# A streaming encoder step with DeltaNet, band attention and experts: six edits to slots, norms, weight loads and engine orders

## The chip, the cores and the metric

The kernel runs on 1 core of one Trainium2 chip. The time is device microseconds of the slowest core, here of the only one. The engines are TensorE (PE, its weight loads PEld), VectorE (DVE), ScalarE (ACT), GpSimd (POOL) and SyncE (SP), which issues most transfers.

## The reference

One layer of an encoder over 1024 prompt rows and 32 sample rows, 1056 in all, with 1024 columns, in float32. Cut to what matters:

```
h    = x * (1 + scale1(c)) + shift1(c)
proj = h @ w_in                  # q, k, v, z, b, a of mixer A; q, k, v of mixer B; gates
yA   = gated DeltaNet            # causal conv of 4 taps, SiLU, l2norm of q and k,
                                 # chunks of 64 rows, a triangular solve, recurrence; 8 heads
yB   = chunk-band softmax attention        # own chunk + 8 before, 8 heads of 64, relative bias
m    = sigmoid(gA) * (yA @ W_upA) + sigmoid(gB) * (yB @ W_upB)
x    = LayerNorm(ALPHA * x + (1 + gate1(c)) * (m @ W_out))
h2   = x * (1 + scale2(c)) + shift2(c)
x    = LayerNorm(ALPHA * x + (1 + gate2(c)) * HierMoE(h2))   # top-1 of 4 groups, top-2 of its 4 experts
l2norm(x) = x * rsqrt(sum(x * x) + 1e-6)
```

The outputs are both streams, the new convolution rows, the new DeltaNet state and the new keys and values of mixer B.

## The kernel before, in words

The 1056 rows are nine tiles of 128 (the last has 32). The stages follow each other: entry (0 to 70 us in the profile), DeltaNet (70 to 803), attention (to 1077.5), merge (to 1410), residual (to 1565), dispatch (to 1588), the 16 experts (to 1900) and the last LayerNorm (to 1931). Each stage is a block of one program per engine; the programs meet by semaphores, and each engine executes its own in the order in which it is written. Full-precision products are three matmuls on a high and a low part of each operand: `split_matmul`, lines 142 to 144 of the profile.

**DeltaNet.** TensorE's program interleaves two streams. One is the projection: steps of three 352-column matmuls. The other is the preparation of a head (`prep`: norms of K and Q, transposes, the products and the triangular solve) and the recurrence of the head before it. The preparation is cut into slots, and `slot_steps(h, n)` tells how many projection steps stand before and behind slot n of head h. For h = -1, the preparation of the first head, there is no recurrence yet; its 60 steps are spread over the slots until they are used up. In `norms` TensorE sums squares over 128 partitions: the squares are the weights and a column of ones is the moving operand, so that each of the nine 128-column tiles gives one column of sums. ScalarE makes the squares (line 671), VectorE scales the sums (line 1090). Before the change each tile is taken in two halves of 64 columns. The stage called BT below is the group of 64x64 products in line 868 that takes RT as weights; ScalarE writes RT (line 706).

**Attention.** Four pairs of heads, p = 0 to 3. Each pair's projection weights are split into a high part, by ScalarE, and a low part, by `low(p, o)`: `w2[b][1] = w[b] - w2[b][0]`, 128x1024, eight subtractions in all. The low part of pair p + 2 is written while pair p is worked on, as soon as the last projection of pair p + 1 has been made (`pj_ready`), and it is used by the next pair's projections (`w_split`).

**Residual.** Tile by tile: y = m @ W_out on TensorE (`y_ready`), which needs `mix_low` of the tile; then VectorE's chain: y by the gate, plus ALPHA x, statistics, `mix_down(t + 2)` (the low part of the mix, two tiles ahead), `lift(t + 1)`, the normalisation, h2. ScalarE makes `mix_up(t + 2)` (the high part) and the root of the variance (`std_ready`), for which VectorE waits. TensorE transposes h2 (line 2000) and computes the router's 20 columns (`route`, line 2008: eight weight tiles of 128 columns by 20 moving columns).

**Dispatch and experts.** VectorE builds a placement matrix `spot`; TensorE multiplies it with the payload (line 2207) to get, for each slot of each expert, the row, its weight and where it goes. Again each weight tile is taken in two halves of 64 columns. SyncE meanwhile starts the weights of the first two experts (`FIRST_EXPERTS`). A ring holds four experts (RING). When the stage ends, SyncE issues the gate rows `gt` (two DMAs of 512 KB), waits until both gathers of x rows `g_in` are in, starts experts 2 and 3, and only then notes that experts have arrived (`arrived`), for which TensorE's first `psU` matmul (line 2493) waits. GpSimd gathers the rows and fills `ob`. VectorE waits for gt, scales it twice, and then copies half of the transposed rows into `xgT` (line 2580), which psU needs too. Behind that TensorE walks through 25 chunks of expert work.

## Time and profile before

| | |
|---|---|
| median of 3 runs | 1932.84 us (1927.7 to 1933.88) |
| the profiled execution's own time | 1932.84 us |
| its span | 1931.0 us |
| PE busy | 1737.3 us, 90% of the span |
| PEld busy | 1447.6 us, 75% |
| DVE busy | 977.2 us, 51% |
| ACT busy | 678.9 us, 35% |
| POOL busy | 119.4 us, 6% |
| mean granted TensorE clock | 0.953 |
| transfers | 219.80 MB, mean 114 GB/s |
| weights of one expert | 2048 KB (wgu) + 1024 KB (wdn), SyncE's queue |
| moved by GpSimd's queue, 1565 to 1602 us | 2.08 MB |

Busy time by stage, from windows of the trace:

| stage, us | length | PE | DVE | ACT | POOL | clock |
|---|---|---|---|---|---|---|
| entry 0-70 | 70.0 | 41.5 | 43.0 | 28.7 | 4.9 | 0.85 |
| first preparation 70-180 | 110.0 | 96.5 | 51.7 | 52.4 | 10.6 | 0.92 |
| DeltaNet 180-803 | 623.0 | 598.3 | 391.1 | 320.6 | 24.8 | 1.00 |
| attention 803-1077.5 | 274.5 | 249.1 | 131.2 | 126.2 | 0.0 | 0.96 |
| merge 1077.5-1410 | 332.5 | 325.9 | 86.3 | 65.9 | 0.0 | 0.99 |
| residual 1410-1565 | 155.0 | 131.9 | 128.0 | 28.8 | 0.0 | 0.89 |
| dispatch, first gathers 1565-1601 | 36.0 | 8.5 | 23.9 | 3.6 | 7.1 | 0.55 |
| experts 1601-1900 | 299.0 | 285.7 | 95.5 | 32.6 | 72.0 | 0.97 |
| last LayerNorm 1900-1931 | 31.0 | 0.0 | 26.6 | 20.0 | 0.0 | 0.50 |

How to read it: an engine that is busy for nearly the whole length of a stage sets that stage's time. Where no engine is, as in dispatch, the time is a chain from one engine to the next. The clock is the share of TensorE's full clock that was granted, as a mean; half is its lower level. A row of the timeline joins equal instructions in a row: `x36` behind it is the number of records, and in `L907 ... 128*64` the 64 is the number of weight columns. A 32-bit matmul that is written once shows as two records.

### The profile page before, as it was taken

The page shows a single profiled execution, that of the slowest core. Times are in us where ns is not written, and L with a number is a line of the kernel's source. Part 1 is how long each engine was busy: PE and PEld are TensorE (multiplying, and loading weights), DVE is VectorE, ACT ScalarE, POOL GpSimd, SP SyncE. Part 2 cuts the span into 40 slices and gives each one's busy share as a digit, 9 for nine tenths or more (in the row PEclk, how much of TensorE's full clock was granted, in tenths as well). Part 3 has the DMA queues.
Part 4 walks back from the last instruction along what each step waited for, and adds up shares of the span by engine and source line. Part 5 has one row for each costly group of instructions (what it writes and reads, how often), then busy time and mean ns, then how long its engine had stood idle before and what let it go on. Part 6 is the DMA issues. An engine that isn't in the chain of part 4 may idle for free. (4 is left out here: it accounts for less than half of the span.)

```text
span 1931.0 us, 31311 instructions
## 1 busy us (share of the span) xinstructions
PE 1737.3 (90%) x12103; PEld 1447.6 (75%) x12104; DVE 977.2 (51%) x2176; ACT 678.9 (35%) x1368; POOL 119.4 (6%) x143
## 2 busy tenths in 40 slices
PE   5798999999999989899998899999989938999991
PEld 2697999999989979787884799998967734444440
DVE  5555847657575674354446121134359962333336
ACT  3455564555556453255444222121021101111114
POOL 0100000000000000000000000000000002222220
PEclk8898999999999999899999999999989958999995
DMA  9311021120201111302308221122063248877765
GB/s 339 130 57 49 24 73 37 49 74 22 73 28 60 41 47 36 126 7 81 124 1 316 80 100 44 39 83 78 23 220 130 95 175 314 303 233 243 233 160 207
DMA packets 69030, 219.80 MB, mean 114 GB/s; under 512 B 8581, under 2 KB 14365, under 8 KB 64805
## 3 DMA queue, kind: packets, MB, share of 16 engines
q1 hardware_dynamic: 61268, 190.20, 27.7%
q0 software_dynamic: 7632, 27.79, 5.9%
q8 instruction: 91, 1.49, 0.3%
q14 instruction: 39, 0.31, 0.1%
HBM read 178.11 MB, written 42.48 MB: 114 GB/s over the span
## 5 line engine op out<-in xcount | busy, mean ns | idle before, releaser
L142 PE MATMUL bk<-hT_high,w_high 128*128 128x352 f32 x840 | 295.0, 351 | 1.1 <-DVE ssq L1253 1.1
L144 PE MATMUL bk<-hT_high,w_low 128*128 128x352 f32 x840 | 272.0, 324 | 0.0
L143 PE MATMUL bk<-hT_low,w_high 128*128 128x352 f32 x840 | 271.8, 324 | 0.0
L2493 PE MATMUL psU<-wgu,xgT 128*128 x400 | 178.9, 601 | 4.5 <-SPq L2396 3.5
L142 PEld LDWEIGHTS bk<-hT_high,w_high 128*128 128x128 f32 x840 | 159.7, 190 | 5.4 <-DVE ssq L1253 1.2
L143 PEld LDWEIGHTS bk<-hT_low,w_high 128*128 128x128 f32 x840 | 160.2, 191 | 0.0
L144 PEld LDWEIGHTS bk<-hT_high,w_low 128*128 128x128 f32 x840 | 159.1, 189 | 0.0
L2493 PEld LDWEIGHTS psU<-wgu,xgT 128*128 128x128 f32 x400 | 76.9, 193 | 101.7 <-issue 101.7
L142 PE MATMUL pg<-hT_high,w_high 128*128 128x352 f32 x384 | 124.7, 325 | 5.8 <-PEq L1359 5.8
L143 PE MATMUL pg<-hT_low,w_high 128*128 128x352 f32 x384 | 123.8, 322 | 0.0
L144 PE MATMUL pg<-hT_high,w_low 128*128 128x352 f32 x384 | 123.6, 322 | 0.0
L1033 DVE SCALAR_TENSOR_TENSOR f<-raw,cw,f 128x1059 f32<-128x1059 f32 x72 | 97.1, 1348 | 9.3 <-ACT f L660 8.6
L2529 ACT ACTIVATE sgx<-psU 128x256 f32<-128x256 f32 x25 | 9.6, 385 | 244.4 <-PE psU L2493 244.4
L2586 DVE TENSOR_TENSOR ab<-psU,sgx 128x256 f32<-128x256 f32 x25 | 10.6, 425 | 154.0 <-ACT sgx L2529 154.0
L2510 PE MATMUL psD<-wdn,aTx 128*128 x192 | 87.4, 598 | 0.0
L1276 DVE TENSOR_TENSOR u<-UV,bk 128x128 f32<-128x128 f32 x72 | 20.3, 282 | 123.9 <-PE bk L1004 123.6
L142 PEld LDWEIGHTS pg<-hT_high,w_high 128*128 128x128 f32 x384 | 72.7, 189 | 6.7 <-issue 6.7
L143 PEld LDWEIGHTS pg<-hT_low,w_high 128*128 128x128 f32 x384 | 72.7, 189 | 0.0
L144 PEld LDWEIGHTS pg<-hT_high,w_low 128*128 128x128 f32 x384 | 72.5, 189 | 0.0
L1497 ACT ACTIVATE pr<-sx,num 128x640 f32<-128x640 f32 (+5 forms) x72 | 50.6, 703 | 53.8 <-DVE num L1682 51.3
L2440 POOL TENSOR_TENSOR wait_cell<-wait_cell 128x1 f32<-128x1 f32 x27 | 18.3, 677 | 816.3 <-DVE idx L2565 816.3
L142 PE MATMUL py<-wo_high,mix_high 128*128 128x512 f32 (+1 forms) x144 | 58.9, 409 | 10.9 <-DVE wo_low L2091 9.4
(451 smaller groups left out, 3799.6 us busy)
## 6 DMA issues: line engine op xcount, KB each, us to landing
wgu<-in_w_gu SPq DMA_DIRECT2D x16, 2048.0 KB, 8.1
wraw<-in_w_gdn SPq DMA_DIRECT2D x32, 512.0 KB, 3.6
wdn<-in_w_dn SPq DMA_DIRECT2D x16, 1024.0 KB, 12.5
wm<-in_w_mod SPq DMA_DIRECT2D x8, 1024.0 KB, 8.4
tmp_x<-x SPq DMA_DIRECT2D x16, 512.0 KB, 5.1
spare<-in_w_mod SPq DMA_DIRECT2D x12, 512.0 KB, 8.8
Dm<-tmp_g_rows SPq DMA_DIRECT2D x8, 576.0 KB, 6.3
EG<-tmp_g_rows SPq DMA_DIRECT2D x8, 576.0 KB, 7.3
```

What stands on the lines that cost most here:

```text
L142: pe.matmul(out, lh, rh, start=start, stop=False)
L143: pe.matmul(out, lh, rl, start=False, stop=False)
L144: return pe.matmul(out, ll, rh, start=False, stop=stop)
L1033: ins = dve.scalar_tensor_tensor(out=f[b][:, 0:CONVW], in0=raw[b][:, k:k + CONVW], scalar=cw[:, a, b, k:k + 1], in1=f[b][:, 0:CONVW], op0= ...
L1276: dve.tensor_tensor(u[:, n % 2, :], tl(UV, n), sw[:, 0:P], ALU.subtract).then_inc(s["u"], 1)
L1497: act.activation(pr[tile(p, t) % 2][e][:, 0:nk], x[e][:, 0:nk], ACT.Exp, scale=SCALE, bias=num[:, e, 1:2], accum_out=num[:, e, 2:3]).then_ ...
L2440: pool.tensor_tensor(waits[:, 0:1], waits[:, 1:2], waits[:, 1:2], ALU.add).then_inc(pdone, 1)
L2493: mm = pe.matmul(psU[b][:, :], xgT[b][:, i, :], c.wgu[:, bass.ds(place, 1), i, :].rearrange("p a c -> p (a c)"), start=(i == 0), stop=(i = ...
L2510: mm = pe.matmul(psD[:, h * 512:(h + 1) * 512], aT[b][:, i, :], c.wdn[:, bass.ds(place, 1), i, h * 512:(h + 1) * 512].rearrange("p a c -> ...
L2529: act.activation(sg[b][:, :], psU[b][:, 0:DE], ACT.Silu).then_inc(sgd, 1)
L2586: dve.tensor_tensor(ab[b][:, :], psU[b][:, DE:2 * DE], sg[b][:, :], ALU.mult).then_inc(a, 1)
```

## The change

Six edits, no arithmetic changed:

1. `slot_steps`: four projection steps a slot instead of five in the preparation of the first head (h < 0).
2. `norms`: each 128-column tile in one matmul instead of two halves.
3. Dispatch: the placement product likewise in whole tiles.
4. Dispatch: SyncE starts all four experts of the ring there; in the experts' stage the wait for the gathers and the two later experts go.
5. Attention: the eight subtractions `low` go from VectorE to GpSimd, in an order of their own.
6. Residual: VectorE's `mix_down(t + 2)` goes to the end of its tile; ScalarE takes the root ahead of `mix_up(t + 2)`.

```diff
--- before.py
+++ after.py
@@ -443,7 +443,7 @@
 
     def slot_steps(h, n):
 
-        per = 5 if h < 0 else 4 if h == HA - 2 else 6
+        per = 4 if h < 0 or h == HA - 2 else 6
         total = start(h + 1) - start(h)
         lo, hi = min(per * n, total), min(per * (n + 1), total)
         return (hi - lo + 1) // 2, (hi - lo) // 2
@@ -903,8 +903,7 @@
                     if use[a, name, g] > 0:
                         pe.wait_ge(free[g], use[a, name, g])
                     for t in range(TILES):
-                        for rows in HALVES:
-                            mm = pe.matmul(stg[g][rows, t:t + 1], tl(sq, t)[:, rows], c.consts[:, C_ONE, 0:1], start=True, stop=True)
+                        mm = pe.matmul(stg[g][:, t:t + 1], tl(sq, t), c.consts[:, C_ONE, 0:1], start=True, stop=True)
                     mm.then_inc(full[g], 1)
 
                 def prep(a):
@@ -1533,6 +1532,15 @@
 
             @block.gpsimd
             def _(pool):
+                for p in range(1, PAIRS):
+                    for o, b in enumerate(ORDER):
+                        if p == 1 and o == 0:
+                            continue
+                        pool.wait_ge(s["w_high"], split(p, o))
+                        if p > 1:
+                            pool.wait_ge(s["pj_ready"], job(p - 1, o, NJ - 1))
+                        pool.tensor_tensor(w2[b][1][:, :, :], w[b][:, :, :], plain(w2[b][0][:, :, :]),
+                                           ALU.subtract).then_inc(s["w_split"], 1)
                 c.retire(pool)
 
             @block.tensor
@@ -1703,15 +1711,6 @@
                         lo, sec = 64 * h, 2 * (m + 1) + h
                         dve.scalar_tensor_tensor(out=mod[lo:lo + 64, m, :], in0=pj[lo:lo + 64, :], scalar=1.0 if sec in (2, 4, 5) else 0.0,
                                                  in1=mod[lo:lo + 64, m, :], op0=ALU.add, op1=ALU.add).then_inc(s["m_taken"], 1)
-
-                def low(p, o):
-
-                    b = ORDER[o]
-                    dve.wait_ge(s["w_high"], split(p, o))
-                    if p > 1:
-                        dve.wait_ge(s["pj_ready"], job(p - 1, o, NJ - 1))
-                    dve.tensor_tensor(w2[b][1][:, :, :], w[b][:, :, :], plain(w2[b][0][:, :, :]),
-                                      ALU.subtract).then_inc(s["w_split"], 1)
 
                 for p in range(PAIRS):
                     st = Chain(dve, s["chain"], PER * p)
@@ -1738,10 +1737,6 @@
                             norm(st, p, i, 1)
                         if i >= 2:
                             out(p, i - 2)
-                        if p == 0 and i in (0, 1):
-                            low(1, i + 1)
-                        if p + 2 < PAIRS and i in (NJ, 2 * NJ, 3 * NJ):
-                            low(p + 2, i // NJ - 1)
                         if p == PAIRS - 1 and i == TILES + 1:
                             take_mod(1)
                     assert st.n == PER, st.n
@@ -2048,10 +2043,10 @@
                 for t in range(TILES + LEADP):
                     if t < TILES:
                         r = rows_of(t)
+                        act.wait_ge(var_ready, t + 1)
+                        act.activation(std[0:r, t:t + 1], mv[0:r, t, 1:2], ACT.Sqrt, bias=eps[0:r, :]).then_inc(std_ready, 1)
                         if t + 2 < TILES:
                             mix_up(t + 2)
-                        act.wait_ge(var_ready, t + 1)
-                        act.activation(std[0:r, t:t + 1], mv[0:r, t, 1:2], ACT.Sqrt, bias=eps[0:r, :]).then_inc(std_ready, 1)
                     if t >= LEADP:
                         u = t - LEADP
                         r = rows_of(u)
@@ -2111,8 +2106,6 @@
                             st.mark(dve.bn_stats(stats[0:r, i * 6:i * 6 + 6], xn[0:r, i * 512:(i + 1) * 512]))
                         st.wait()
                         dve.bn_aggr(mv[0:r, t, :], stats[0:r, :]).then_inc(var_ready, 1)
-                        if t + 2 < TILES:
-                            mix_down(t + 2)
                         if t + 1 < TILES:
                             lift(t + 1)
                         dve.wait_ge(std_ready, t + 1)
@@ -2135,15 +2128,14 @@
                         dve.tensor_tensor(rows, xn[0:r, :], gt[0:r, 1, s, :], ALU.mult).then_inc(norm, 1)
                         dve.wait_ge(norm, t + 1)
                         dve.tensor_tensor(rows, rows, gt[0:r, 2, s, :], ALU.add).then_inc(h2_ready, 1)
+                        if t + 2 < TILES:
+                            mix_down(t + 2)
                 dve.wait_ge(rt, TILES)
                 dve.wait_ge(r_in, 32)
                 full = TILES - 1
                 st.mark(dve.tensor_tensor(c.lg[:, 0:full, :], psr[:, 0:full * NR].rearrange("p (t n) -> p t n", n=NR),
                                           br[:, :].unsqueeze(1).to_broadcast([P, full, NR]), ALU.add))
                 st.link(dve.tensor_tensor(c.lg[0:SR, full, :], psr[0:SR, full * NR:TILES * NR], br[0:SR, :], ALU.add))
-
-
-FIRST_EXPERTS = 2
 
 
 def phase_dispatch(nc, c):
@@ -2184,7 +2176,7 @@
             @block.sync
             def _(sp):
                 sp.dma_start(rid[:, :], d["row_id"]).then_inc(small, 16)
-                for e in range(FIRST_EXPERTS):
+                for e in range(RING):
                     sp.dma_start(c.wgu[:, e, :, :], d["w_gu"][e]).then_inc(c.w_in[e], 16)
                     sp.dma_start(c.wdn[:, e, :, :], d["w_dn"][e]).then_inc(c.w_in[e], 16)
 
@@ -2203,9 +2195,8 @@
                     pe.wait_ge(spots, j + 1)
                     for t in range(TILES):
                         r = rows_of(t)
-                        for half in (slice(0, P // 2), slice(P // 2, P)):
-                            mm = pe.matmul(pso[half, 0:2 * TCH], spot[0:r, j, t, half], flat2(payload[0:r, j, t, :, :]),
-                                           start=(j + t == 0), stop=(j == 1 and t == TILES - 1))
+                        mm = pe.matmul(pso[:, 0:2 * TCH], spot[0:r, j, t, :], flat2(payload[0:r, j, t, :, :]),
+                                       start=(j + t == 0), stop=(j == 1 and t == TILES - 1))
                 mm.then_inc(rows_T, 1)
 
             @block.scalar
@@ -2398,11 +2389,6 @@
                 rows = d["gate_rows"].rearrange("(g s k) c -> g s (k c)", g=4, s=2)
                 for q in range(2):
                     sp.dma_start(gt[:, q, :], rows[3, q].partition_broadcast(P)).then_inc(gt_in, 16)
-                for b in range(2):
-                    sp.wait_ge(g_in[b], 16)
-                for e in range(FIRST_EXPERTS, RING):
-                    sp.dma_start(c.wgu[:, e, :, :], d["w_gu"][e]).then_inc(c.w_in[e], 16)
-                    sp.dma_start(c.wdn[:, e, :, :], d["w_dn"][e]).then_inc(c.w_in[e], 16)
                 for e in range(RING - 1):
                     arrived(e, 32)
                 with sp.Fori(1, NE // RING) as m:
```

TensorE's order in the preparation of the first head, from its first BT group (RT by N) on; bk is the result in PSUM, hT and w the projection's operands. Before:

```order
L868 MATMUL bk<-RT,N 64x64 x18
L142 MATMUL bk<-hT_high,w_high 128x352
L143 MATMUL bk<-hT_low,w_high 128x352
L144 MATMUL bk<-hT_high,w_low 128x352
L868 MATMUL bk<-N,RT 64x64 x18
L142 MATMUL bk<-hT_high,w_high 128x352
L143 MATMUL bk<-hT_low,w_high 128x352
L144 MATMUL bk<-hT_high,w_low 128x352
L898 MATMUL bk<-consts,f 128x128 x9
```

The same place now:

```order
L868 MATMUL bk<-RT,N 64x64 x18
L142 MATMUL bk<-hT_high,w_high 128x352
L143 MATMUL bk<-hT_low,w_high 128x352
L144 MATMUL bk<-hT_high,w_low 128x352
L142 MATMUL bk<-hT_high,w_high 128x352
L143 MATMUL bk<-hT_low,w_high 128x352
L144 MATMUL bk<-hT_high,w_low 128x352
L868 MATMUL bk<-N,RT 64x64 x18
L142 MATMUL bk<-hT_high,w_high 128x352
L143 MATMUL bk<-hT_low,w_high 128x352
L144 MATMUL bk<-hT_high,w_low 128x352
L142 MATMUL bk<-hT_high,w_high 128x352
```

Between the groups stand two steps of three matmuls where one stood: the steps come later in the preparation, ahead of the BT group there are nine fewer.

TensorE's order at one norm in the dense stretch, head 1's K. Before:

```order
L144 MATMUL bk<-hT_high,w_low 128x352
L907 MATMUL bk<-consts,kt 64x1 x18
L865 MATMUL bk<-f 128x128 x9
L1004 MATMUL bk<-S,WE 128x128
L1007 MATMUL bk<-S,WE 128x128
```

Now:

```order
L144 MATMUL bk<-hT_high,w_low 128x352
L906 MATMUL bk<-consts,kt 128x1 x9
L865 MATMUL bk<-f 128x128 x9
L1003 MATMUL bk<-S,WE 128x128
L1006 MATMUL bk<-S,WE 128x128
```

Eighteen matmuls with 64 columns of weights have become nine with 128; nothing around them moved.

SyncE's order from the dispatch stage into the experts' (rid are row numbers, wgu and wdn an expert's weights, gt the gate rows; the branches end one stage and begin the next). Before:

```order
L2186 DMA rid<-in_row_id 128x9
L2188 DMA wgu<-in_w_gu 128x4096
L2189 DMA wdn<-in_w_dn 128x2048
L2188 DMA wgu<-in_w_gu 128x4096
L2189 DMA wdn<-in_w_dn 128x2048
L2183 UNCONDITIONAL_BRANCH
L2392 UNCONDITIONAL_BRANCH
L2400 DMA gt<-tmp_gate_rows 128x1024 x2
L2404 DMA wgu<-in_w_gu 128x4096
L2405 DMA wdn<-in_w_dn 128x2048
L2404 DMA wgu<-in_w_gu 128x4096
L2405 DMA wdn<-in_w_dn 128x2048
```

Now:

```order
L2178 DMA rid<-in_row_id 128x9
L2180 DMA wgu<-in_w_gu 128x4096
L2181 DMA wdn<-in_w_dn 128x2048
L2180 DMA wgu<-in_w_gu 128x4096
L2181 DMA wdn<-in_w_dn 128x2048
L2180 DMA wgu<-in_w_gu 128x4096
L2181 DMA wdn<-in_w_dn 128x2048
L2180 DMA wgu<-in_w_gu 128x4096
L2181 DMA wdn<-in_w_dn 128x2048
L2175 UNCONDITIONAL_BRANCH
L2383 UNCONDITIONAL_BRANCH
L2391 DMA gt<-tmp_gate_rows 128x1024 x2
```

The weights of experts 2 and 3 have moved ahead of the gate rows, which are now issued behind eight weight transfers; the wait for the gathers between them is gone.

## Rows read from the trace of the kernel before

**Rows 1.** Windows: length, busy of each engine (records), clock, DMA share, GB/s
```profile
180.00:803.00 623.00, 598.33 (x5622) 566.97 (x5622) 391.13 (x854) 320.64 (x661) 24.81 (x23) 1.00 0.14 46
...
803.00:1077.50 274.50, 249.06 (x1863) 189.78 (x1862) 131.15 (x505) 126.17 (x275) 0.00 (x0) 0.96 0.32 113
```

**Rows 2.** waits of TensorE, 180 to 803 us: total us, times, longest
```profile
PE bk L907 <- ACT N L671: 4.1, 7, 1.4
```

**Rows 3.** timeline of the first head's preparation: start us, us, what [idle before]
```profile
118.32 0.32 PE L142 MATMUL bk<-hT_high,w_high 128*128 128x352 f32 x1
...
118.80 0.32 PE L142 MATMUL bk<-hT_high,w_high 128*128 128x352 f32 x1
...
119.03 1.17 ACT L671 ACTIVATE kt<-f 128x1152 f32<-128x1152 f32 x1
...
120.80 1.22 PE L907 MATMUL bk<-consts,kt 128*64 128x1 f32 x36
...
148.38 2.19 PE L868 MATMUL bk<-RT,N 64*64 64x64 f32 x36 [5.31 <-ACT RT L706]
...
156.41 2.18 PE L898 MATMUL bk<-consts,f 128*128 128x128 f32 x9 [2.25 <-ACT f L666]
```

**Rows 4.** timeline of the residual stage
```profile
1479.14 1.22 DVE L2105 TENSOR_TENSOR x<-py,gt 128x1024 f32<-128x1024 f32 x1
...
1488.72 0.48 PE L142 MATMUL py<-wo_high,mix_high 128*128 128x512 f32 x1
...
1492.65 1.22 DVE L2105 TENSOR_TENSOR x<-py,gt 128x1024 f32<-128x1024 f32 x1
...
1499.72 1.85 PE L2008 MATMUL p_rt<-wr,h2T 128*128 128x20 f32 x16
```

**Rows 5.** dispatch to first expert: three windows, then the timeline
```profile
1567.00:1582.00 15.00, 1.80 (x4) 1.00 (x4) 13.23 (x55) 0.21 (x1) 0.00 (x0) 0.50 0.94 398
1570.00:1576.00 6.00, 1.80 (x4) 1.00 (x4) 5.02 (x30) 0.21 (x1) 0.00 (x0) 0.50 1.03 437
1582.00:1589.00 7.00, 4.71 (x72) 4.19 (x72) 5.46 (x19) 0.00 (x0) 0.00 (x0) 0.68 0.03 13
...
1588.97 0.80 SPq L2400 DMA_DIRECT2D gt<-tmp_gate_rows  x2
...
1594.23 1.23 DVE L2572 TENSOR_SCALAR gt<-gt 128x2048 f32<-128x2048 f32 x1 [4.10 <-DMA gt<-tmp_gate_rows]
...
1597.56 0.69 DVE L2580 COPY xgT<-psT 128x512 f32<-128x512 f32 x1 [0.72 <-PE psT L2482]
...
1601.05 1.22 PE L2493 MATMUL psU<-wgu,xgT 128*128 x1 [3.54 <-SPq L2396]
```

**Rows 6.** timeline of one norm in the dense stretch
```profile
199.69 1.22 PE L907 MATMUL bk<-consts,N 128*64 128x1 f32 x36 [0.44 <-ACT N L671]
...
200.84 0.30 PEld L1004 LDWEIGHTS bk<-S,WE 128*128 128x128 f32 x2
```

**Rows 7.** timeline of 16-record groups with 128 columns of weights
```profile
1486.20 1.85 PE L2008 MATMUL p_rt<-wr,h2T 128*128 128x20 f32 x16
...
1487.90 1.07 PE L2000 MATMUL pt_x<-consts,h 128*128 128x128 f32 x8
...
1551.44 3.60 PE L2008 MATMUL p_rt<-wr,h2T 128*128 128x20 f32 x16 [8.18 <-ACT h2T L2061]
```

**Rows 8.** dispatch matmul, timeline; then the window at its end
```profile
1582.54 4.71 PE L2207 MATMUL ps_rows<-payload,spot 128*64 128x72 f32 x72 [8.60 <-DVE spot L2304]
...
1585.00:1588.00 3.00, 2.25 (x40) 1.93 (x36) 2.05 (x14) 0.00 (x0) 0.00 (x0) 0.75 0.02 5
```

**Rows 9.** GpSimd's subtraction beside VectorE, timeline
```profile
92.39 2.40 POOL L811 TENSOR_TENSOR w_low<-wraw,w_high 128x1024 fp32r<-128x1024 f32 x1 [18.42 <-ACT w_high L625]
...
93.50 5.13 DVE L1033 SCALAR_TENSOR_TENSOR f<-raw,cw,f 128x1059 f32<-128x1059 f32 x3 [2.17 <-ACT f L660]
...
146.42 4.00 DVE L1033 SCALAR_TENSOR_TENSOR f<-raw,cw,f 128x1059 f32<-128x1059 f32 x3
```

## The prediction

> **What bounds the kernel now.** I read first the busy time by stretch and by slice (the table of the profile above, and [rows 1]). From 180 to 803 us, the DeltaNet stage after its first head, TensorE is busy 598.33 of 623 us; in attention 249.06 of 274.5 us. VectorE is busy 391.13 and 131.15 us there. So in these stages TensorE is the line along which time runs: work added to it lengthens the kernel, work taken from VectorE gives nothing while VectorE has slack. Then the waits of TensorE between 180 and 803 us: the largest that bears on an edit is the wait for the squares, 4.1 us over 7 heads [rows 2]. Then the timeline around each edit. In the first preparation of a head (h = -1, 120 to 180 us) TensorE stands 5.31 us until ScalarE has written RT, and 2.25 us before the transposes of V [rows 3]. In the residual stage VectorE runs without a gap: its first instruction of a tile comes at 1479.14 and the next tile's at 1492.65, 13.51 us later [rows 4]. Between the stages (1565 to 1601 us) nothing is dense; the order is a chain: VectorE's dispatch arithmetic, the 72 matmul records of L2207, VectorE again, the barrier, the gathers and gate rows, VectorE's copy into xgT, and the first psU matmul at 1601.05, which waited 3.54 us for SyncE's note that the expert is there [rows 5].
>
> **The change part by part.** Durations are from the one profiled execution (span 1931.0 us, time 1932.84 us, which is also the median of the three runs). The sum is made against 1932.84.
>
> *Fewer projection steps in the slots of the first preparation (5 to 4).* A step is three matmuls, 0.48 us (118.32 to 118.80 [rows 3]). Nine slots give 9 x 1 = 9 steps less before the BT stage, and 9 more behind it; the total of 60 stays. The BT stage starts at 148.38 because RT is late, not because TensorE is. Can RT come earlier? Its chain begins with the norms at 120.80, and those need ScalarE's square of K, which ends at 119.03 + 1.17 = 120.20 [rows 3]. So at most 0.5 us, and the longer norm below takes that back. TensorE then only waits longer at BT, and the nine steps follow behind: 9 x 0.48 = 4.3 us. One of them comes to lie in the 2.25 us wait before L898, less 0.5, and one runs while the clock is still at its lower level, plus up to 0.5. I take +4.0. Bounds: the whole wait before L898 swallows steps, +2; none is swallowed, +4.8.
>
> *Norms with the whole tile as weights.* Before: 9 tiles x 2 halves x 2 records = 36 records of 64 columns, from 199.69 to the next weight load at 200.84, 1.15 us or 0.032 us each [rows 6]. After: 18 records with 128 columns of weights. The trace has no such norm, but it has the same form with 20 moving columns: L2008, 16 records from 1486.20 to 1487.90, 0.106 us each [rows 7]. At that price 18 records take 1.91 us, +0.76 a norm. Two norms in each of 8 heads; the first head's two lie before BT, where TensorE waits anyway. Fourteen remain in the dense stretch: 14 x 0.75 = +10.5. Only little can hide there: the wait for the squares [rows 2] hangs on a chain that TensorE itself paces (the K norm, then VectorE, then ScalarE), so it moves along. Bounds: if weight columns are all that counts and nothing overlapped before, 0; if fewer records are all that counts (0.032 us each), 14 x (0.58 - 1.15) = -8; above, +12. The value is that of L2008, the nearest form.
>
> The Trainium skill speaks for the change here: "TensorE: Matmul & The Clock Gate", section "The mechanism", says that a weight load runs beside matmuls in flight only when the row group differs, and its section "LDWEIGHTS" puts a load at its columns by 1.2 GHz, the same for two halves as for one whole; the halves share all their rows, so by this page the term is 0. This case's trace disagrees: 0.032 us for 64 columns against 0.106 for 128.
>
> *The dispatch matmul, likewise without halves.* Before, 72 records end at 1582.54 + 4.71 = 1587.25. The granted clock from 1585 to 1588 is 0.75, half until about 1586.5 and full behind [rows 8]. After: 36 records with 128 columns; L2008 at the lower level needs 3.60 us for 16 [rows 7], 0.21 each less its tail. The first 18 take 3.9 us, to 1586.4, the others 18 x 0.106 = 1.9 us, to 1588.3, and 0.3 us to the end: +1.3. Bounds: 0 and +3.2 (lower level throughout).
>
> *All four experts' weights in the dispatch stage.* Before, two experts (6.29 MB) move at a mean 398 GB/s from 1567 to 1582, and the queue is nearly idle (13 GB/s) until the gate rows are issued at 1588.97; those land at 1594.23 [rows 5]. After, 12.58 MB stand ahead of the gate rows in SyncE's queue. At 398 GB/s from 1567 on, 9.3 MB have moved at 1590.3 (the old 1588.97 plus 1.3), 3.3 MB remain, then come the 1.05 MB of gate rows, while the gathers and fills of ob take their share on GpSimd's queue. Gate rows last of all: 6.4 MB at 398 GB/s, landing at 1606.4. Gathers yielding, and the 437 GB/s of 1570 to 1576 throughout: about 1599.5. I take 1604.5. Behind the wait for gt on VectorE stand two scalings (the first 1.23 us), a memset and the copy xgT (0.69) [rows 5], 3.4 us; for that copy TensorE's first psU waits. It starts at 1607.9 against 1601.05: +6.9, of which 1.3 is the line above. Bounds +1.5 and +8.8. What goes is SyncE's wait for the gathers and the late note, 3.54 us; what is late next is gt. The expert loop behind is TensorE's own time, so a later start moves its whole end.
>
> *Low parts of the attention weights on GpSimd.* Eight subtractions leave VectorE, which had 143 us of slack in that stage [rows 1]: gain 0. On GpSimd such an instruction takes 2.40 us, and it stops VectorE: three L1033 take 5.13 us where GpSimd overlaps them for 1.29 us, 4.00 us undisturbed [rows 9], so 1.13 us lost. The skill's "GPSIMD Engine Reference", section "Specifications", names such contention for VectorE instructions with two SBUF inputs; the trace agrees. Eight times at most 2.1 us of stop, in a stage where VectorE is half idle: 0, bounds -0.5 and +2 on TensorE's line. The weights are needed a head pair later, so 2.4 us in place of 1.2 is hidden.
>
> *Residual stage.* mix_down goes from the middle to the end of VectorE's tile, ScalarE's root ahead of mix_up. VectorE's sum stays 13.51 us a tile. TensorE may then start tile t + 1 only when VectorE starts tile t; its matmuls of a tile take 1488.72 to 1499.72, 11.0 us [rows 4], under 13.51, so the result is still there in time. The third tile starts with a cold array (TensorE idles some 8 us before it), which costs up to 0.5. 0, bounds -4 (the stage's last small matmuls, now nearer to dense work, catch the full clock: 3.60 us would be 1.85 [rows 7]) and +2.
>
> Sum: 4.0 + 10.5 + 6.9 + 0 + 0 = +21.4; 1932.84 + 21.4 = 1954.
>
> **The rivals.** *A, the norms cost nothing more* (columns of weights count, halves did not overlap). For it: each column is loaded once either way. Against it: 0.032 and 0.106 us in one trace [rows 6, 7]. Then the norm term is 0 and the dispatch matmul's too: 4.0 + 5.6 = +9.6, 1942.4 (the page quoted above leads here).
>
> *B, gt does not wait* (the four experts are in before it matters, or queue order does not bind). For it: the queue stood nearly idle for 7 us before 1588.97 [rows 5], and that gap is now used. Against it: 12.58 MB at 398 GB/s from 1567 need until 1598.6. Then psU starts when the gathers allow, about 1601: 4.0 + 10.5 + 0 = +14.5, 1947.3.
>
> *C, not slower: TensorE pays by the record.* If each small matmul costs its 0.032 us whatever the width of its weights, a norm falls from 1.15 to 0.58 us, -8.0 in the dense stretch, and the dispatch matmul loses half its records, -2.2. With 4.0 and 5.6: -0.6, 1932.2. It decides once a record of 128 columns costs less than about 0.05 us; against it stands every such row of the trace.
>
> *D, GpSimd stops VectorE where TensorE waits for it* in attention: 8 x 2.1 = 17 us of stop less 9.8 us of work gone: +7 on top, 1961. Against it: VectorE's slack [rows 1].
>
> **How the numbers follow.** Forecast 0.65, A 0.10, B 0.12, C 0.04, D 0.04; 0.05 for mishaps in either direction. The time is the forecast's, 1954. Range: forecast alone 1947 to 1960 from its terms' bounds; down to 1941 to take in A and B, and up to 1963, where D lies with the residual stage's +2. A measurement of this kernel tells about 0.3% (5.8 us) from no change. Slower by more than that: forecast, A, B, D and part of the rest, 0.91; within it: C and a little more, 0.06; faster: 0.03.
>
> **What would show it.** At h = -1: a TensorE wait for RT of 7 us or more, and the first L1004 matmul of the recurrence about 4 us later. Norm groups of 18 records with 1.9 to 2.1 us each; a group near 1.2 says A, under 0.8 says C. The dense stretch from first to last recurrence slot 10 us longer. ps_rows ends 1.3 us later behind its start. Weight DMAs back to back until about 1598, VectorE's wait "DVE gt <- DMA gt" of over 10 us in place of 4.1, and the first psU 12 to 20 us behind the gate rows' issue; a wait for xg instead says B. In attention, GpSimd busy about 19 us and TensorE's waits unchanged; new waits for VectorE say D. I am wrong as a whole if the stages outside these places move by more than 2 us.

## The result and the profile after

The changed kernel takes 1966.93 us (median of 4 runs, 1965.87 to 1969.08) against 1933.36 us for the kernel before: ratio 1.017, interval 1.0154 to 1.0186, slower by 33.6 us. The forecast was 1954 with a range up to 1963: the direction holds, the size does not, and the time lies above the range. The profiled execution has a span of 1963.3 us against 1931.0, +32.3. Cut at the first record of each stage, the two timelines give (times in us, each from the start of one event to the start of the next):

| stretch | before | after | difference | forecast |
|---|---|---|---|---|
| start to the first norm | 120.80 | 120.17 | -0.6 | 0 |
| first norm to first recurrence matmul | 59.18 | 62.05 | +2.9 | +4.0 |
| to the first score matmul (DeltaNet) | 621.96 | 647.55 | +25.6 | +10.5 |
| attention | 275.81 | 275.24 | -0.6 | 0 |
| merge | 339.25 | 339.64 | +0.4 | 0 |
| residual and dispatch, to the placement product | 165.54 | 164.97 | -0.6 | 0 |
| placement product to first psU | 18.51 | 23.10 | +4.6 | +6.9 |
| first psU to the end | 329.95 | 330.58 | +0.6 | 0 |

So 25.6 of the 32.3 us lie in the dense part of DeltaNet. Windows of the changed kernel, over that part, over a norm, and over what follows the norm (columns as in [rows 1]):

```profile
182.22:829.77 647.55, 624.24 (x5366) 595.11 (x5365) 391.07 (x854) 320.57 (x661) 24.80 (x23) 0.97 0.13 44
194.00:197.00 3.00, 2.65 (x24) 2.59 (x24) 1.06 (x5) 1.61 (x3) 0.00 (x0) 1.00 0.00 0
198.00:201.00 3.00, 3.00 (x15) 3.00 (x15) 1.37 (x2) 0.00 (x0) 0.00 (x0) 0.51 0.56 175
```

The granted clock is 0.97 where [rows 1] has 1.00. It is not 0.97 throughout: the third row shows 0.51 in a stretch in which TensorE is busy all the time, a little behind a norm. The timeline there:

```profile
193.78 2.06 PE L906 MATMUL bk<-consts,kt 128*128 128x1 f32 x18
...
196.19 2.98 PE L865 MATMUL bk<-f 128*128 128x128 f32 x18 [0.35 <-DVE col L1089]
```

The norm takes 2.06 us in place of 1.22 [rows 6]; during the 18 records behind it the clock falls to its lower level and stays there some 3.4 us. Between the two groups TensorE stands still for only 0.35 us. Cut into windows of 2 us, the dense part has ten such places, each at the end of one of its 14 norms or less than 2 us behind it, and none in the kernel before. The sum of (1 - clock) x 2 us over the windows below full clock is 17.0 us, 1.7 us a fall.

The second part is the dispatch stage. Timeline of the changed kernel:

```profile
1609.62 8.56 PE L2198 MATMUL ps_rows<-payload,spot 128*128 128x72 f32 x36 [8.60 <-DVE spot L2295]
...
1618.22 0.20 DVE L2314 TENSOR_SCALAR slot_row_cols<-ps_rows 128x36 f32<-128x36 f32 x1 [4.51 <-PE ps_rows L2198]
...
1619.90 0.80 SPq L2391 DMA_DIRECT2D gt<-tmp_gate_rows  x2
...
1629.17 1.23 DVE L2558 TENSOR_SCALAR gt<-gt 128x2048 f32<-128x2048 f32 x1 [8.12 <-DMA gt<-tmp_gate_rows]
...
1632.72 2.92 PE L2479 MATMUL psU<-wgu,xgT 128*128 x3 [1.35 <-DVE xgT L2566]
```

The placement product takes 8.56 us against 4.71 [rows 8]. The gate rows are used 9.27 us behind their issue, against 5.26 [rows 5], and TensorE's wait for SyncE's note (3.54 us in [rows 5]) has gone, so that psU starts 3.55 us behind the first use of the gate rows in place of 6.82. Product, gate rows and this last stretch give 3.85 + 4.0 - 3.3 = +4.6.

### The profile page after: what moved, and what is told of

Its sections match the earlier page's. It is cut to its first block and busy times, and to the rows that moved or that the text cites. A ratio compares the mean times of both kernels' runs of the same rounds, so it can differ in the third digit from the quotient of the medians.

```text
span 1963.3 us, 30663 instructions
## 1 busy us (share of the span) xinstructions
PE 1769.9 (90%) x11779; PEld 1483.2 (76%) x11780; DVE 970.0 (49%) x2168; ACT 678.7 (35%) x1368; POOL 136.7 (7%) x151
## 5 line engine op out<-in xcount | busy, mean ns | idle before, releaser
L142 PE MATMUL py<-wo_high,mix_high 128*128 128x512 f32 (+1 forms) x144 | 59.0, 410 | 18.8 <-DVE wo_low L2086 11.3
L142 PE MATMUL pu<-hT_high,w_high 128*128 128x352 f32 x192 | 62.8, 327 | 4.2 <-DVE hT_low L1906 2.3
```

The lines of the kernel that those rows point to most:

```text
L142: pe.matmul(out, lh, rh, start=start, stop=False)
```

## The experiments

Each ran beside the kernel before, both on one chip; the ratios are against those runs of it.

**Is it the norms, by themselves?** The kernel before with the norms in whole tiles:

```diff
-                        for rows in HALVES:
-                            mm = pe.matmul(stg[g][rows, t:t + 1], tl(sq, t)[:, rows], c.consts[:, C_ONE, 0:1], start=True, stop=True)
+                        mm = pe.matmul(stg[g][:, t:t + 1], tl(sq, t), c.consts[:, C_ONE, 0:1], start=True, stop=True)
```

> The kernel before with one edit: the norms in whole tiles. Theory 1 (the norm's own records and the clock): in the changed kernel each norm takes 1.95 us in place of 1.15, 14 x 0.8 = +11 us, and the granted clock falls to half behind ten of the 14 norms of the dense stretch, about 3.4 us each at half clock, 1.7 us lost each, +17. This edit alone then gives both: the DeltaNet stage about 26 us longer, 1959 to 1961 us in all. Theory 2 (the clock falls because the other edit of that stage, fewer projection steps in the slots, moved work): no falls here, 1944 to 1946 us.

1959.85 us, ratio 1.0139 (1.012 to 1.0157). And the changed kernel with the same edit undone:

> The changed kernel with the norms back in halves. Theory 1: no fall of the clock between 180 and 800 us, 1966.9 less 26 to 28: 1939 to 1941 us. Theory 2 (falls belong to the fewer projection steps): falls remain, 1956 us.

1939.68 us, ratio 1.0038 (1.0025 to 1.0051). The dense part of each, first the one with whole tiles, then the changed kernel with halves:

```profile
181.63:830.54 648.91, 625.78 (x5366) 596.51 (x5365) 391.19 (x854) 320.56 (x661) 24.81 (x23) 0.97 0.14 44
```

```profile
182.90:806.16 623.26, 598.39 (x5618) 567.45 (x5617) 391.06 (x854) 320.30 (x661) 24.75 (x23) 1.00 0.14 46
```

648.9 against 622.0 us: the norms alone carry +27 us, and without them the dense part is 623.3. Eleven falls of the clock, 18.8 us lost, in the first. In the second there is one, at 704 us behind a norm in halves: halves are not safe against it in every case, they only seldom meet it. The theory that the fewer slot steps bring the ten falls is out: with them and norms in halves there is one, without them and norms in whole tiles eleven.

**What in a norm brings the clock down?** Two kernels with the same 18 records of 128 columns of weights. In one, 56 columns of ones are moved through in place of 1:

```diff
-                        mm = pe.matmul(stg[g][:, t:t + 1], tl(sq, t), c.consts[:, C_ONE, 0:1], start=True, stop=True)
+                        mm = pe.matmul(stg[g][:, 56 * t:56 * t + 56], tl(sq, t), c.consts[:, C_ONE, 0:56], start=True, stop=True)
```

> The kernel before with norms in whole tiles, and 56 columns of ones moved through each tile's weights in place of 1 (VectorE reads every 56th column of the result). Theory 1a (the clock falls because next to nothing moves through the array for 2 us): the records keep their 0.107 to 0.12 us each and the clock holds, +11 to 13 us, 1944 to 1947. Theory 1b (it falls because the stretch is bound by weight loads, whatever moves): falls as in the run with one column, 1959 to 1962.

1942.86 us, ratio 1.0059 (1.0039 to 1.0078). Its dense part, and one norm with what follows:

```profile
180.19:813.58 633.39, 608.53 (x5367) 578.85 (x5365) 391.12 (x854) 320.30 (x661) 24.74 (x23) 1.00 0.14 45
...
276.82 2.11 PE L906 MATMUL bk<-consts,kt 128*128 128x56 f32 x18
```

The norm takes the same time (2.11 us), TensorE is as busy (96% of the dense part in both runs), the same 0.35 us lies behind the norm, and the clock never falls. The dense part is 11.4 us longer than before: that is the records' own price (taken here with 56 columns, 2.11 us a norm in place of 2.06), for which the forecast had 10.5. The difference to the run above, 648.9 - 633.4 = 15.5 us, is the clock. Moving 55 more columns, whose result nobody reads, makes the kernel 17 us faster than with one (1942.86 against 1959.85).

In the other kernel a projection step stands between a norm's tiles 5 and 6:

```diff
+                        if t == 5:
+                            run(fill, 1)
+                            debt[0] += 1
```

> The kernel before with norms in whole tiles, and one projection step (three matmuls of 352 columns) taken from behind the norm and put between its tiles 5 and 6. Theory 1a': what counts is the unbroken 2 us of one-column records; cut into two of about 1.1 and 0.9 us the clock holds, 1944 to 1946. Theory 1b': what counts is the total of such work around a norm; the falls stay, 1959 to 1961.

1970.29 us, ratio 1.0193 (1.0174 to 1.0213): slower still. Timeline around one norm:

```profile
194.25 1.17 PE L913 MATMUL bk<-consts,kt 128*128 128x1 f32 x10
195.28 0.41 PE L142 MATMUL bk<-hT_high,w_high 128*128 128x352 f32 x1
...
195.84 0.95 PE L913 MATMUL bk<-consts,kt 128*128 128x1 f32 x8
...
197.15 3.87 PE L869 MATMUL bk<-f 128*128 128x128 f32 x18 [0.35 <-DVE col L1096]
```

The clock falls in thirteen places (23.9 us lost). 0.5 us of dense work between the two pieces did not protect it; the norm only ended later. Both expectations fell here, since neither had more falls than in the whole norm. The dense part is 9.6 us longer than in the first run. The lost clock accounts for 5.1 us of it. The rest is TensorE standing still, 27.6 us in place of 23.1: the step that was put into the norm is missing behind it, where TensorE now waits longer for ScalarE's squares of the next one. The waits for them in the dense part (total us, times, longest), in the first run and in this one:

```profile
PE bk L906 <- ACT N L671: 2.5, 5, 0.7
...
PE bk L913 <- ACT N L671: 7.1, 7, 1.4
```

So this edit changed two things, the break inside the norm and the wait ahead of the next. Which of them brought the additional falls is not settled.

**Why are halves cheaper?** The kernel before, with each norm's halves in another order:

```diff
-                    for t in range(TILES):
-                        for rows in HALVES:
+                    for rows in HALVES:
+                        for t in range(TILES):
```

> The kernel before with the norms' 18 half-tile matmuls in another order: nine with the first 64 columns, then nine with the second, in place of alternating. Theory 1 (the two halves run beside each other because they use different columns of the array, which makes a pair of 64 cheaper than one of 128): 0.053 us a record or more, 1.9 us a norm, +10 us, and falls of the clock as with whole tiles, up to +27. Theory 2 (a record of 64 columns costs 0.032 us in any order): no change, 1933.

1960.53 us, ratio 1.0162 (1.0145 to 1.0179), for a pure change of order. The same norm and its successor, then a window behind it:

```profile
279.17 2.05 PE L907 MATMUL bk<-consts,kt 128*64 128x1 f32 x36
281.57 3.88 PE L865 MATMUL bk<-f 128*128 128x128 f32 x18 [0.35 <-DVE col L1090]
...
282.00:285.00 3.00, 3.00 (x16) 3.00 (x15) 1.09 (x1) 0.00 (x0) 0.00 (x0) 0.50 0.23 81
```

36 records of 64 columns take 2.05 us in this order, 0.057 us each, and 1.22 us when the halves alternate. So it is not the width of the weights: neighbouring records that use different columns of the array run beside each other. In the trace of the kernel before, the weight loads come in pairs 0.007 us apart (one of each half, by all appearance; the records do not name the half), and the next pair follows after 0.058 us; in this run single loads follow each other at 0.058 us. With all of one half in a row, or with whole tiles, nothing pairs. The falls come with it, eleven.

The Trainium skill, "TensorE: Matmul & The Clock Gate", section "LDWEIGHTS (loading the stationary operand)", puts a load at its columns by 1.2 GHz: by estimate from that, 0.053 us for 64 and 0.107 for 128. The trace agrees where nothing alternates (0.057 and 0.11 us from record to record). Its section "The mechanism" lets a weight load run beside matmuls in flight only where the row group differs. The trace differs from that sentence: both halves use all 128 rows, only their columns differ, and alternating them takes 0.8 us off a norm.

**The placement product.** In whole tiles alone, and the same with seven matmuls of constants ahead of it, where TensorE waits 8.6 us:

```diff
+                for _ in range(7):
+                    pe.matmul(pso[:, 0:512], c.consts[:, C_ID, :], flat2(c.consts[:, 0:4, :]), start=True, stop=True)
                 for j in range(2):
                     pe.wait_ge(spots, j + 1)
```

> The kernel before with one edit: the placement product of the dispatch stage in whole tiles. In the changed kernel its 36 records took 8.56 us, all at the lower clock, against 4.71 for 72. Theory 1 (its own records, and a clock that does not come up in them): 8.5 us here too, first psU 3.9 us later behind the first record, +4 us in all. Theory 2 (what I forecast: the clock rises after half of them, and the slow stretch in the changed kernel comes from the other transfers running beside it): 6 us, +1.3.

> As the run before (placement product in whole tiles), with seven 512-column matmuls of constants put on TensorE ahead of it, where it waits 8.6 us for VectorE; their result is overwritten. Theory 1: with the full clock granted the 36 records take 36 x 0.107 = 3.9 us, first psU 4.6 us earlier than without them, 1 us earlier than in the kernel before. Theory 2 (the records are slow for another reason, such as contention with the weight transfers): above 6 us.

1933.49 us, ratio 1.0018 (1.0006 to 1.003), and 1929.9 us, ratio 0.9998 (0.9988 to 1.0007). From the product's start to the first psU the two take 22.03 us (+3.5) and 17.99 us. Without the fillers, the product and a window over its second half:

```profile
1580.61 8.56 PE L2206 MATMUL ps_rows<-payload,spot 128*128 128x72 f32 x36 [8.60 <-DVE spot L2303]
...
1584.60:1589.20 4.60, 4.57 (x20) 4.11 (x19) 0.09 (x1) 0.00 (x0) 0.00 (x0) 0.50 0.00 0
```

With them:

```profile
1579.60 4.67 PE L2208 MATMUL ps_rows<-payload,spot 128*128 128x72 f32 x36 [0.19 <-DVE spot L2305]
...
1582.00:1584.30 2.30, 2.27 (x18) 2.05 (x18) 1.48 (x9) 0.00 (x0) 0.00 (x0) 1.00 0.00 0
```

The 8.56 us stand here too, where the transfers move 4 GB/s at first and 0 later; in the changed kernel they move 426 GB/s beside the product, and it takes the same 8.56. So contention is out. The clock does not come up during 8.5 us of busy TensorE. With the full clock granted beforehand the same 36 records take 4.67 us, 0.13 each; I had expected 3.9.

In the kernel before, with halves, the clock came up some 4 us into the product [rows 8]. That is not what makes halves cheap: in five other profiles with halves it did not come up, and the product took 5.17 or 5.18 us, as in the run with four slot steps:

```profile
1586.90 5.17 PE L2207 MATMUL ps_rows<-payload,spot 128*64 128x72 f32 x72 [8.60 <-DVE spot L2304]
```

At the lower level throughout, the product takes 5.17 us in halves and 8.56 in whole tiles; at full clock 2.91 (in the last run below) and 4.67. The loss of the alternation is most of the price; the rise of the clock was worth 0.46 us to the kernel before.

**Four experts early.**

```diff
-                for e in range(FIRST_EXPERTS):
+                for e in range(RING):
```

and the wait for the gathers and the two later experts removed.

> The kernel before with one edit: all four experts' weights issued in the dispatch stage, the wait for the gathers gone. Theory 1 (gate rows queue behind the weights, the late note goes): from the first placement record to the first psU 18.5 us before; here the gate rows land 9 us after their issue in place of 5, VectorE's two scalings and copy follow, TensorE no longer waits for SyncE's note; 19 to 19.5 us, +0.7. Theory 2 (my forecast, gate rows last of all): 24 us, +5.6.

1939.35 us, ratio 1.0042 (1.0026 to 1.0059). The theory that I had formed from the changed kernel falls, and the forecast's stands:

```profile
1593.79 0.80 SPq L2400 DMA_DIRECT2D gt<-tmp_gate_rows  x2
...
1604.47 1.94 PE L2477 MATMUL psT<-consts,xg 128*128 128x128 f32 x8 [12.39 <-DMA xg<-tmp_h,idx]
...
1609.29 1.23 DVE L2567 TENSOR_SCALAR gt<-gt 128x2048 f32<-128x2048 f32 x1 [14.35 <-DMA gt<-tmp_gate_rows]
```

The gate rows are used 15.5 us behind their issue, 5 us even behind the gathered tile. From the placement product to the first psU it takes 25.95 us against 18.51, +7.4. In the changed kernel the slower placement product hides most of this: the weights are on their way meanwhile, and together the two edits cost 4.6 us, not 3.5 + 7.4. Counted from the product's start, the gate rows are even used earlier there, after 19.55 us in place of 22.40. GpSimd's gathers are issued 3.4 us later there, behind the longer product; that the gate rows then share the transfers less with them is likely, and not shown.

**Slots of the first preparation, four steps in place of five.**

> The kernel before with one edit: four projection steps a slot in the first head's preparation in place of five. From the first norm to the first recurrence matmul 59.2 us before, 62.05 in the changed kernel. Theory 1 (TensorE only waits longer for RT, and the steps follow behind): 61.8 us, a wait for RT of 7.4 to 8.1 us in place of 5.3, +2.6 in all, 1933.3 against 1930.6. Theory 2 (my forecast's size): +4.0.

1935.38 us, ratio 1.0018 (1.0008 to 1.0028). From the first norm to the first recurrence matmul 61.80 us against 59.18, +2.6. The dense part behind it is 1.4 us longer than before, with one fall of the clock at 702 us. The waits of TensorE there, and the transposes of V:

```profile
PE bk L868 <- ACT RT L706: 8.1, 1, 8.1
...
PE bk L898 <- ACT f L666: 1.8, 1, 1.8
...
156.62 1.20 PE L898 MATMUL bk<-consts,f 128*128 128x128 f32 x9 [1.77 <-ACT f L666]
```

In the kernel before the same transposes take 2.18 us [rows 3]: there the clock falls once more at 156.3 us, and here, with two projection steps ahead of that wait in place of one, it does not.

**Attention and residual stage alone.**

> The kernel before with the attention's eight subtractions on GpSimd and the residual stage's new orders on VectorE and ScalarE, nothing else. Theory 1 (both lie off the critical path): attention 275 to 276 us long as before, the residual stage within 1 us of before, 1930 to 1932 in all. Theory 2 (GpSimd's work stops VectorE where TensorE waits for it): attention 5 us longer, 1936 or more.

1932.02 us, ratio 1.0003 (0.9994 to 1.0012). The window over its attention stage:

```profile
801.21:1076.40 275.19, 250.06 (x1869) 190.70 (x1868) 124.25 (x497) 126.38 (x275) 18.96 (x8) 0.96 0.32 113
```

GpSimd is busy 18.96 us, VectorE 7 us less than before, the stage as long as before (275.8). Neither edit shows a cost.

**A version that beats both.** First SyncE's notes of experts 0 and 1 ahead of its wait for the gathers:

```diff
+                for e in range(FIRST_EXPERTS):
+                    arrived(e, 32)
                 for b in range(2):
                     sp.wait_ge(g_in[b], 16)
...
-                for e in range(RING - 1):
+                for e in range(FIRST_EXPERTS, RING - 1):
                     arrived(e, 32)
```

> The kernel before with one edit: SyncE notes the arrival of experts 0 and 1 before it waits for the two gathers. Theory: TensorE's wait of 3.54 us before the first psU goes, what is late next is VectorE's copy into xgT, which ended 2.8 us before psU began: first psU 2.7 us earlier, -2.5 us. Rival: the note waits for the gathers through something else, or the copy is late too; no change.

1929.95 us, ratio 0.9991 (0.9982 to 1.0001): not told apart from before by its time. By its profile the placement product is 16.51 us ahead of psU in place of 18.51, and psU waits for VectorE's copy:

```profile
1595.70 0.69 DVE L2582 COPY xgT<-psT 128x512 f32<-128x512 f32 x1 [0.79 <-PE psT L2484]
...
1596.71 6.04 PE L2495 MATMUL psU<-wgu,xgT 128*128 x7 [1.04 <-DVE xgT L2582]
```

Then with it matmuls of constants in three waits of TensorE: six ahead of the first BT stage, seven ahead of the placement product (as above, but in halves), three ahead of the first gathered tile.

> The kernel before with SyncE's notes first as in the run before, and with matmuls of constants, whose results are overwritten, in three places where TensorE waits and its clock falls: six (512 columns) ahead of the BT stage of the first head's preparation, seven ahead of the placement product, three ahead of the first gathered tile. Theory (the clock is what these waits cost beyond themselves): first recurrence matmul 1.5 to 2 us earlier behind the first norm, placement product 2.3 to 2.6 us in place of 4.7, transposes of the first gathered tile 1.0 in place of 1.9, first psU group 7.5 in place of 10.1, with the notes -10 us: 1920 to 1923. Rival (the fillers end late or their clock is lost again before the work comes): each place gives less than 1 us, 1926 to 1929.

1924.66 us (median of 7), ratio 0.9966 (0.9955 to 0.9978): 6.6 us faster than the kernel before in its own runs, 0.34%, and 5.3 us faster than the run with SyncE's notes alone. Its timeline:

```profile
142.97 5.31 PE L939 MATMUL bk<-consts 128*128 128x512 f32 x12
148.56 1.26 PE L868 MATMUL bk<-RT,N 64*64 64x64 f32 x36 [0.27 <-ACT RT L706]
...
1584.19 2.91 PE L2212 MATMUL ps_rows<-payload,spot 128*64 128x72 f32 x72 [0.63 <-DVE spot L2309]
...
1590.91 5.49 PE L2523 MATMUL psD<-consts 128*128 128x512 f32 x6 [3.80 <-DVE wait_cell L2577]
1596.45 1.09 PE L2489 MATMUL psT<-consts,xg 128*128 128x128 f32 x8
1598.59 7.13 PE L2500 MATMUL psU<-wgu,xgT 128*128 x16 [1.05 <-DVE xgT L2589]
```

The fillers end where the awaited data comes. BT takes 1.26 us in place of 2.19 [rows 3], the placement product 2.91 in place of 4.71 [rows 8]. From the first norm to the recurrence 57.74 us against 59.18, from the placement product to psU 14.40 against 18.51. The gain is smaller than the 8 to 11 us expected: the stretch from the first y matmul to the placement product is 0.8 us longer than before, the placement product did not reach 2.6 us, and in this profile the clock fell once in the dense part, at 699 us.

## Why the prediction was right or wrong

*Norms with whole tiles: the step that failed.* Its working was "At that price 18 records take 1.91 us", times 14. The records' own price is right: 11.4 us measured in the run with 56 columns, 10.5 forecast. What is missing is the clock. The step took the durations of full clock for granted, for the norm and for all behind it, where [rows 1] shows 1.00 over the whole part, and it had no case in which the change itself brings the clock down. Its upper bound of +12 was a bound on records only. 17.0 us of lost clock in the changed kernel are more than the whole miss of 13 us. I had looked for the clock where TensorE stands still, and it fell in a dense stretch, behind norms around which TensorE stands still for at most 0.5 us at a time (1.4 us ahead of the last one), with one column moved through each tile's weights. The run with 56 columns has the same waits and no fall.

*The dispatch matmul: the step that failed with it.* Forecast +1.3, bound +3.2, measured +3.85. It assumed that the clock would rise in the middle of the product as it did before; with whole tiles it never rose. This was a case that the forecast named (lower level throughout), sized 0.65 us too low. Its prices by the record, 0.21 and 0.106 us from L2008, were too low as well: 0.24 at the lower level (8.56 us by 36) and 0.13 at the full one (4.67 by 36).

*Four experts early.* Right in its mechanism, and alone even larger than forecast (+7.4; the forecast had 5.6 for it). In the changed kernel the two together came to +4.6 in place of 6.9, within the bounds. That owes something to luck: the product's own term was too small, and the overlap of the two, which the sum did not have, took off more. The gate rows came late behind the weights, and psU waited for the copy behind them, as it said. It gave 10 us and more for VectorE's wait for gt; that was 8.12 us in the changed kernel, where the slower product lies in the same time, and 14.35 in the kernel with this edit alone.

*Slots.* Mechanism as forecast: the wait for RT grew from 5.31 to 7.44 us. Size +2.6 to +2.9 against +4.0, in its bounds. The wait before the transposes of V fell from 2.25 to 1.76 us, the 0.5 that it had taken off. What it did not have is that the clock's second fall, at the transposes of V, goes: they take 1.20 us in place of 2.18.

*Attention and residual stage.* 0 forecast; -0.6 and -0.6 in the profile, 1.0003 alone.

*The rivals.* A (norms cost nothing) and C (a price by the record) are out by the 2.06 us. C's picture is refuted twice: 36 records cost 1.22 or 2.05 us by their order. B is out by VectorE's waits for gt, 8.12 us in the changed kernel in place of 4.10. D is out by the run of the two edits alone. The forecast's own argument against A, 0.032 against 0.106 us a record, was right, but for a reason that it did not know, the alternation.

The single runs add up to 26.9 + 3.5 + 8.1 + 3.5 + 0.6 = 42.6 us (each ratio by the 1931 to 1933 us of the kernel before in their runs), against 33.6 for the change. Some 6 us of the difference is the overlap of the two dispatch edits, 3.5 + 7.4 - 4.6; the other 3 us are within what the intervals of five ratios leave open.

## What to carry to other kernels

Two halves of a weight tile that alternate can cost less than the whole tile: 1.22 us against 2.06 here. Small matmuls with full-width weights and one moving column were paid twice in this kernel: for their weight loads (11 us), and for a lower clock in the dense work behind them (15.5 us). Price such an edit with both levels of the clock, and look for the granted clock behind every stretch in which little moves, busy or not. Where TensorE waits a few microseconds ahead of work on the critical path, matmuls of constants whose result is overwritten had the clock at its full level when the data came, in both runs that tried it; they ended less than 0.7 us ahead of it. A filler that ends later than the data comes would delay the work.

## What the runs showed of the hardware that I had not expected

- The granted clock fell with TensorE busy but for waits of at most 0.5 us around the norm (1.4 us ahead of the last one): behind 18 records of 128 weight columns and one moving column (2.06 us), at ten norms of 14 in one profile and eleven in another, about 3.4 us at the lower level each. With 56 moving columns in the same 2.11 us it did not fall once in 14. The Trainium skill, "TensorE: Matmul & The Clock Gate", section "What's actually happening", says that the clock gate follows how busy the engine has been. By the profile's busy share these two cases are alike, so that share does not tell which of them loses its clock.
- The clock did not rise during 8.56 us of records with 128 weight columns and 72 moving ones that began at the lower level, in three profiles of three. With the same product in alternating halves it rose after some 4 us in four profiles (4.71 to 4.87 us), and not at all in five (5.17 or 5.18 us).
- Records whose weights lie in different columns of the array overlap when they alternate: 36 of 64 columns in 1.22 us, their weight loads in pairs 0.007 us apart, and in 2.05 us when grouped. The order of two loops was worth 30 us (1960.53 against 1930.64).
- A norm in alternating halves, too, can be followed by a fall: of the 14 in the dense part, in three profiles with halves (the changed kernel with halves, the one with four slot steps, the one with fillers) the last norm, at about 700 us, was, and no other; in the kernel before and the other profiles with alternating halves none was. It is the norm ahead of which TensorE stands still longest, 1.4 us, but it does so in all of these profiles, so that wait alone does not decide it.
